# Attention outputs and decayed keys transposed by DMAs in place of TensorE, in a hybrid decoder block

## The edit

TensorE no longer transposes the decayed keys and the attention outputs, and VectorE no longer copies them from PSUM. SyncE, which only loaded tiles, now follows the same slots and items as the other engines and issues a transposing DMA for each: of `EX[:, 0:512]` in slot 19 of a group, and of `att_tm` when VectorE has normalised it. VectorE waits for the DMA of two outputs ago before it writes `att_tm` again. The intra-group product moves from slot 23 to 22, the state product and what follows it one or two slots later, `T_Q` one slot later. The loads of `x` tiles 8 to 31 are issued by GpSimd. The users of PSUM banks 0, 1, 2 and 4 are numbered anew without the transposes.

```diff
-T_Q = 7
+T_Q = 8
...
-T_KD = 21
-T_AT = 25
-T_SN = 23
-T_UP = 25
-T_CA = 25
-T_O = 28
-T_SQ = 29
-T_NS = 31
-T_RS = 32
+T_KD = 19
+T_AT = 24
+T_SN = 25
+T_UP = 26
+T_CA = 26
+T_O = 30
+T_SQ = 31
+T_NS = 33
+T_RS = 34
 T_M1 = 38
 T_OH = 40
-T_KM = 21
-T_A = 23
+T_A = 22
...  pe_attn
-        def tr(gs):
-            bank = ring("tr", gs)
-            pe.wait_ge(S["a_tm"], gs + 1)
-            for qi in range(2):
-                mm = pe.transpose(out=psb(bank)[:, qi * 128:(qi + 1) * 128], in_=att_tm[gs % 2][:, qi, :],
-                                  identity=ident[:])
-            mm.then_inc(S["a_tr"], 1)
...  kq_job
+            if x == 3 and h > 0:
+                pe.wait_ge(S["a_tm"], 8 * h)
...  pe_step
-        k = grp(j, s_, T_KD)
+        k = grp(j, s_, T_A)
         if k >= 0:
-            pe.wait_ge(S["h_ex"], k + 1)
+            pe.wait_ge(S["h_qe"], k + 1)
             if k >= 1:
                 pe.wait_ge(S["h_m1"], k)
-            for i in range(4):
-                t = pe.transpose(out=psb(7)[:, i * 128:(i + 1) * 128], in_=EX[:, i * 128:(i + 1) * 128],
-                                 identity=ident[:])
-            t.then_inc(S["h_kd"], 1)
-        k = grp(j, s_, T_A)
-        if k >= 0:
-            pe.wait_ge(S["h_qe"], k + 1)
-            pe.wait_ge(S["h_kdm"], k + 1)
...
         k = grp(j, s_, T_SN)
         if k >= 0:
             pe.wait_ge(S["h_vt"], k + 1)
-            pe.wait_ge(S["h_kdm"], k + 1)
+            pe.wait_ge(S["h_kdm"], 16 * k + 16)
...  dve_attn, evac
             dve.wait_ge(S["a_rden"], gs + 1)
+            if gs >= 2:
+                dve.wait_ge(S[f"a_att{gs % 2}"], 16 * (gs // 2))
             dve.tensor_tensor(out=att_tm[gs % 2], in0=O[:, :, 0:128],
...
-        def att_copy(gs):
-            h, s_ = gs // 8, gs % 8
-            dve.wait_ge(S["a_tr"], gs + 1)
-            dve.tensor_copy(out=attT[:, h, s_ * 256:(s_ + 1) * 256],
-                            in_=psb(RB[("tr", gs)])[:, 0:256]).then_inc(S["a_att"], 1)
...  dve_step
-        k = grp(j, s_, T_KM)
-        if k >= 0:
-            dve.wait_ge(S["h_kd"], k + 1)
-            dve.tensor_copy(out=kd_tm, in_=psb(7)[:, 0:512].rearrange("p (c k) -> p c k", c=4)).then_inc(S["h_kdm"], 1)
...  pool_attn
+                if 2 <= x < 26:
+                    pool.wait_ge(S["n_xn"], x - 1)
+                    pool.dma_start(out=xt[(x + 6) % 8], in_=x_seq[(x + 6) * 128:(x + 7) * 128, :]).then_inc(
+                        S[f"x2_in{(x + 6) % 8}"], 16)
...  SyncE
+        def att_block(gs):
+            sp.wait_ge(S["a_tm"], gs + 1)
+            sp.dma_start(out=attT[:, gs // 8, (gs % 8) * 256:(gs % 8 + 1) * 256].rearrange("p (c t) -> p c t", c=2),
+                         in_=att_tm[gs % 2].rearrange("p c d -> p (c d)"), transpose=True).then_inc(
+                             S[f"a_att{gs % 2}"], 16)
+
+        issued, muls, rows = 0, 0, 0
+        for h, kind, x in ITEMS:
+            if kind != "u":
+                if kind != "n" and x == 1 and h > 0:
+                    att_block(8 * h - 1)
+                yield
+                continue
+            if x == 0 and h + 1 < H:
+                sp.wait_ge(S["bt"], 2 * h + 2)
+                sp.dma_start(out=Btf, in_=btab_in[h + 1].rearrange("p a b -> p (a b)")).then_inc(S["bt_in"], 16)
+            if x - 1 in MASK_TR:
+                mask_rows(h, MASK_TR[x - 1])
+            if x - 3 in MASK_TR:
+                half = MASK_TR[x - 3]
+                sp.wait_ge(S["mk_out"], 16 * (6 * h + (2 if half == 0 else 6)))
+                rows = NM * h + (NM if half else 7)
+            if x in EVAC_AT:
+                att_block(8 * h + EVAC_AT[x])
+            if x - 2 in MUL_AT:
+                muls = NM * h + MUL_AT[x - 2] + 1
+            while issued < min(rows, muls + NCHUNK):
+                mask_load(issued)
+                issued += 1
+            yield
+        att_block(63)
+
+    def sp_step(sp, j, s_):
+        k = grp(j, s_, T_KD)
+        if k >= 0:
+            sp.wait_ge(S["h_ex"], k + 1)
+            if k >= 1:
+                sp.wait_ge(S["h_sn"], k)
+            sp.dma_start(out=kd_tm, in_=EX[:, 0:512], transpose=True).then_inc(S["h_kdm"], 16)
```

More of the change, by code:

```diff
@@ L102 @@
 SEMS = (
-    "a_att a_bm a_const a_exp a_mul a_pv a_qk a_rden a_tm a_tr ba_in0 ba_in1 bh_in0 bh_in1 bt bt_in c_d "
+    "a_bm a_const a_exp a_mul a_pv a_qk a_rden a_tm ba_in0 ba_in1 bh_in0 bh_in1 bt bt_in c_d "
     "c_e c_in const d_mm d_o f_aT f_g f_sg f_th f_u fd_in0 fd_in1 g0_in0 g0_in1 g1_in0 g1_in1 gB_in g_gm "
-    "g_m0 g_mT g_mm g_mtr g_sel g_top gq h_A h_AT h_L1 h_L2 h_S h_Sb h_b h_const h_eu h_ex h_kd h_kdm "
+    "g_m0 g_mT g_mm g_mtr g_sel g_top gq h_A h_AT h_L1 h_L2 h_S h_Sb h_b h_const h_eu h_ex h_kdm "
     "h_m1 h_nk h_ns h_o h_oh h_qe h_qg h_rl h_rs h_s1 h_s2 h_s3 h_sg h_sm h_sn h_sq h_st h_te h_v h_vt "
@@ L110 @@
     "mk_in2 mk_in3 mk_in4 mk_in5 o_st0 o_st1 x1_st0 x1_st1 x1_st2 x1r_in0 x1r_in1 x_in0 x_in1 x_in2 x_in3 "
-    "x_in4 x_in5 x_in6 x_in7 xres_in0 xres_in1 xres_in2 "
[1 row of a table added]
 ).split()
@@ L302, in build_program @@
     H_COST = [0.0] * NSLOT
-    for t_, n_, c_ in ((T_Z, 4, 0.43), (T_V, 4, 0.45), (T_Q, 2, 0.44), (T_G, 2, 0.44), (T_KD, 1, 0.4), (T_SN, 1, 0.25),
+    for t_, n_, c_ in ((T_Z, 4, 0.43), (T_V, 4, 0.45), (T_Q, 2, 0.44), (T_G, 2, 0.44), (T_A, 1, 0.15), (T_SN, 1, 0.25),
                        (T_O, 1, 0.25), (T_NS, 1, 0.12)):
@@ L378, in build_program @@
     EVAC_AT = {FIRST[s_] + PVLAG: s_ - 1 for s_ in range(1, 8)}
-    TR_AT = {FIRST[s_] + PVLAG + 2: s_ - 1 for s_ in range(1, 8)}
-    COPY_AT = {FIRST[s_] + PVLAG + 3: s_ - 1 for s_ in range(1, 8)}
     def pv_units(x):
@@ L394, in build_program @@
             users.append(("u", 72 * h_ + x_))
-            if x_ in TR_AT:
-                users.append(("tr", 8 * h_ + TR_AT[x_]))
             if x_ in MASK_TR:
@@ L402, in build_program @@
                 FOUR.add(users[-1])
-            if x_ == 2 and h_ > 0:
-                users.append(("tr", 8 * h_ - 1))
-    users.append(("tr", 63))
     RB, LAST, seen = {}, {}, {0: None, 1: None, 2: None, 4: None}
@@ L443, in ring @@
                     pe.wait_ge(S["v_out"], 8 * (i0 // 20) + JOBS[i0 % 20][1] + 1)
-                elif k0 == "tr":
-                    pe.wait_ge(S["a_att"], i0 + 1)
                 elif k0 == "mt":
@@ L572, in pe_attn @@
                     pv(h, u)
-                if x in TR_AT:
-                    tr(8 * h + TR_AT[x])
                 if x in MASK_TR:
@@ L584, in pe_attn @@
                         pv(h - 1, ui)
-                if x == 2 and h > 0:
-                    tr(8 * h - 1)
                 if x == NPRE - 1:
@@ L593, in pe_attn @@
             pv(7, ui)
-        tr(63)
     def pe_step(pe, j, s_):
@@ L613, in pe_step @@
                 mm.then_inc(S["h_z"], 1)
-        k = grp(j, s_, T_KD)
-        if k >= 0:
-            pe.wait_ge(S["h_ex"], k + 1)
-            if k >= 1:
-                pe.wait_ge(S["h_m1"], k)
-            for i in range(4):
-                t = pe.transpose(out=psb(7)[:, i * 128:(i + 1) * 128], in_=EX[:, i * 128:(i + 1) * 128],
-                                 identity=ident[:])
-            t.then_inc(S["h_kd"], 1)
         k = grp(j, s_, T_A)
@@ L625, in pe_step @@
             pe.wait_ge(S["h_qe"], k + 1)
-            pe.wait_ge(S["h_kdm"], k + 1)
+            if k >= 1:
+                pe.wait_ge(S["h_m1"], k)
             for c in range(2):
@@ L726, in act_attn @@
                 if x < 32:
-                    act.wait_ge(S[f"x_in{x % 8}"], 16 * (x // 8 + 1))
+                    if x < 8:
+                        act.wait_ge(S[f"x_in{x}"], 16)
+                    else:
+                        act.wait_ge(S[f"x2_in{x % 8}"], 16 * (x // 8))
                     if x >= 1:
@@ L948, in dve_attn @@
                     evac(8 * h + EVAC_AT[x])
-                if x in COPY_AT:
-                    att_copy(8 * h + COPY_AT[x])
                 if x == 0:
@@ L961, in dve_attn @@
                     evac(8 * h - 1)
-                if x == 3 and h > 0:
-                    att_copy(8 * h - 1)
             if pend:
@@ L970, in dve_attn @@
         evac(63)
-        att_copy(63)
     def dve_step(dve, j, s_):
@@ L1181, in pool_main, with x_tile, sp_attn, mask_rows @@
         att.finish()
-    def sp_main(sp):
[L1185 to L1190, removed]
+    def x_tile(sp, ti):
+        sp.dma_start(out=xt[ti % 8], in_=x_seq[ti * 128:(ti + 1) * 128, :]).then_inc(S[f"x_in{ti % 8}"], 16)
+    def sp_attn(sp):
+        def mask_rows(h, half):
+            sp.wait_ge(S["g_mT"], 2 * h + half + 1)
+            for t_ in range(2, 4) if half == 0 else range(4, 8):
+                r0 = 66 * h + MROW[t_]
+                q0 = (t_ - 2 - 2 * half) * 256
+                sp.dma_start(out=mask_d[r0:r0 + 2 * t_ + 1, :],
+                             in_=mask_out[0:2 * t_ + 1, q0:q0 + 256]).then_inc(S["mk_out"], 16)
+        def mask_load(c):
+            s_, m = CHUNKS[c % NM]
```

(39 more changed lines are left out.)

## The program it belongs to

```python
h = rmsnorm(x, attn_norm_g)
hq, hf, hi, hg, aq, ak, av, gl = jnp.split(h @ w_in, IN_SPLITS, axis=-1)

# recurrence, chunks of 64 tokens: q_, k_, v_, log f
b = jnp.cumsum(lf_, axis=2)
o = einsum(q_ * exp(b), state) + einsum(attn_with_decay, v_)
k_dec = k_ * exp(b_last - b)
new_state = exp(b_last) * state + einsum('bhsk,bhsv->bhkv', k_dec, v_)
y_hg = (rmsnorm(o, out_gain) * silu(g)) @ w_branch_hg

# attention: own block of 256 (causal) and the top 3 past blocks by q . mean(k)
p = softmax([logits_own, logits_selected] + t5_bias)
y_at = (p_own @ v_own + p_past @ v_past) @ w_branch_attn

x = x + (sigmoid(gl0) * y_hg + sigmoid(gl1) * y_at) @ w_out
h2 = rmsnorm(x, ffn_norm_g)
x = x + (silu(h2 @ w_ffn_gate) * (h2 @ w_ffn_up)) @ w_ffn_down
```

## Where the time went without the edit

| | |
|---|---|
| median of 3 runs | 1937.88 us (1937.82 to 1992.77) |
| the profiled execution's own time | 1936.18 us |
| its span, slowest core | 1934.6 us (cores: 1927.4 to 1934.6) |
| mean granted TensorE clock | 0.982 on that core |
| busy: TensorE, its weight loads | 1778.7 us (92%), 1135.8 us (59%) |
| busy: VectorE, ScalarE, GpSimd | 1105.9 (57%), 1030.6 (53%), 435.2 us (22%) |
| chain that ended last, by engine | PE 72%, DVE 8%, issue 8%, ACT 6%, POOL 3%, DMA 2% |

### Its profile

How to read it: one execution, slowest core, us unless ns; L and a number is a source line. 1 busy time by engine, 2 the same in 40 slices (tenths; PEclk the granted TensorE clock), 3 DMA queues, 4 the chain that set the end, 5 groups by cost and what they waited for, 6 DMA issues and landing times.

```text
span 1934.6 us, 44943 instructions; the slowest of 8 cores (1927.4 to 1934.6 us)
## 1 busy us (share of the span) xinstructions
PE 1778.7 (92%) x15069; PEld 1135.8 (59%) x15232; DVE 1105.9 (57%) x2476; ACT 1030.6 (53%) x2012; POOL 435.2 (22%) x662
## 2 busy tenths in 40 slices
PE   4678999989999989989899898999998999999999
PEld 3457767757678577577686684444444444444444
DVE  3767877778788687677787782111154333333111
ACT  5987777778778777787787782111143111111000
POOL 3432222213223213123222232333131111110000
PEclk9989999999999999999999998999999999999999
DMA  9402212113125023022122225332195775430332
GB/s 251 146 23 59 55 23 64 41 32 71 25 48 79 2 61 66 15 61 52 32 55 42 45 58 82 44 44 27 18 267 147 95 85 53 42 33 12 109 114 104
DMA packets 138685, 129.66 MB, mean 67 GB/s; under 512 B 70528, under 2 KB 111584, under 8 KB 138464
## 3 DMA queue, kind: packets, MB, share of 16 engines
q0 software_dynamic: 79472, 42.48, 17.4%
q1 hardware_dynamic: 58992, 84.30, 15.2%
HBM read 152.19 MB, written 17.02 MB: 87 GB/s over the span
## 4 chain that ended last, share of the span: by engine, by line
PE 72%; DVE 8%; issue 8%; ACT 6%; POOL 3%; DMA 2%; DVEq 0%; ACTq 0%; SPq 0%; another core or an unknown queue 0%; POOLq 0%
PE ps L1438 8%; PE ps L1419 8%; PE ps L1414 8%; PE ps L471 5%; PE ps L496 5%; PE ps L611 4%; PE ps L551 4%; PE ps L665 4%; PE ps L1241 3%; PE ps L1237 3%; PE ps L1250 3%; PE ps L1245 3%; PE ps L477 2%; PE ps L520 2%; PE ps L680 2%
## 5 line engine op out<-in xcount | busy, mean ns | idle before, releaser
L741 ACT ACTIVATE arena<-ps 128x512 bf16<-128x512 f32 (+1 forms) x560 | 307.6, 590 | 52.1 <-PE ps L524 45.6
L551 PE MATMUL ps<-arena 128*128 128x129 bf16 x2240 | 219.6, 222 | 12.3 <-DVE arena L899 9.9
L551 PEld LDWEIGHTS ps<-arena 128*128 128x128 bf16 x2240 | 168.7, 99 | 34.8 <-issue 19.9
L1448 ACT ACTIVATE arena<-ps 128x512 f32<-128x512 f32 x88 | 52.4, 597 | 247.5 <-PE ps L1414 247.5
L899 DVE TENSOR_TENSOR arena<-arena 128x1024 bf16<-128x1024 bf16 x216 | 166.1, 769 | 17.6 <-ACT arena L741 15.9
L520 PE MATMUL ps<-arena 128*128 128x256 bf16 x576 | 156.7, 274 | 20.9 <-ACT arena L741 8.9
L1414 PE MATMUL ps<-hT,arena 128*128 128x512 bf16 x692 | 166.6, 381 | 4.0 <-DVE ohgT L1459 3.3
L1109 POOL TENSOR_SCALAR arena<-arena 128x128 bf16<-128x128 f32 x256 | 110.9, 449 | 258.2 <-DVE arena L996 225.9
L1419 PE MATMUL ps<-hT,arena 128*128 128x512 bf16 x688 | 164.8, 379 | 0.8
L1114 POOL TENSOR_TENSOR arena<-arena 128x512 f32<-128x512 f32 x64 | 93.4, 1460 | 244.3 <-DVE arena L1015 238.5
L1455 DVE SCALAR_TENSOR_TENSOR arena<-arena,ps 128x512 f32<-128x512 f32 x88 | 60.5, 688 | 153.5 <-ACT arena L1448 153.5
(11 more groups left out here) (187 smaller groups left out, 3497.7 us busy)
## 6 DMA issues: line engine op xcount, KB each, us to landing
arena<-mask_d SPq DMA_DIRECT2D x216, 128.0 KB, 3.2
arena<-w_in POOLq DMA_DIRECT2D x72, 256.0 KB, 6.4
attT<-x_seq SPq DMA_DIRECT2D x16, 512.0 KB, 6.6
ohgT<-x_seq SPq DMA_DIRECT2D x16, 512.0 KB, 7.4
hT<-x_seq SPq DMA_DIRECT2D x16, 512.0 KB, 10.2
out<-hT SPq DMA_DIRECT2D x16, 512.0 KB, 8.9
hT<-out SPq DMA_DIRECT2D x32, 256.0 KB, 2.8
out<-hT SPq DMA_DIRECT2D x32, 256.0 KB, 2.0
```

What stands on the lines that cost most here:

```text
L551: mm = pe.matmul(O[:, qi * 130:qi * 130 + 129], P[:, c:c + 128], Vaug[:, 2 * n + r_, 0:129], start=(n == 0 and r_ == 0 and qi == 0), stop= ...
L741: act.activation(out=PT[u % 6][:, 0:w], in_=PS[RB[("u", u)]][:, 0:w], func=AF.Exp).then_inc(S["a_exp"], 1)
```

## Expected

TensorE was taken to bound the woven stretch until about 1150 us: 1937.9 less 52.6 (transposes and idle time) and 2.7 (QK waits) gives 1882.6 us; 15 us given back makes about 1898 us, range 1872 to 1945.

## Measured

The kernel now needs 2.4% more time.

| kernel | median | ratio to before, 95% interval |
|---|---|---|
| before | 1938.22 us (1937.82 to 1992.77) | |
| changed | 1983.78 us (1979.46 to 1987.68) | 1.0235 [1.0201, 1.0269] |

The account below looks back on a forecast made before the run.

Parts of the forecast that it names:

- TensorE bounds the woven stretch, so what leaves it comes off the end: Until about 1150 us, TensorE busy 370.68 of 400 us: time taken from it shortens the end, less what turns into waits.
- The value of the removed work, 55 us: On TensorE: transposes of lines 620 and 560 with idle time before them, 52.6 us, plus QK's copy waits, 2.7 us.
- The keys' DMA has 4.9 us (seven slots of 0.88 us less the exponential) and lands in 3.8 us, so it just fits: Between exponential (slot 18) and state matmuls (slot 25): 4.9 us of room against 3.8 us, taken from same-size mask loads.
- 15 us given back for new waits (some 25 groups waiting 0.6 us): Allowance for key DMAs late behind mask loads and for new waits where removed transposes had filled gaps: 15 us.
- The rival that the prediction named, 64 groups waiting 1.6 us and an end at 1985 us: State matmuls wait for slow or queued key DMAs, 102 us in all; slower by over 2% was given 0.14.
- Attention outputs hidden until the merge, x tiles free, no cost after 1150 us: Attention DMAs hidden, x tiles from GpSimd touch only the first 80 us and count zero, work after 1150 us unchanged.

## Review

### Why the prediction was wrong

The main cause first. In half of the groups the state product stands in TensorE's queue before the keys' transposing DMA has landed, and the whole engine stands with it: 60.9 us in 32 waits. With the product reading untransposed keys and the same DMAs still running, the kernel took 1915.5 us against 1983.8, so this wait, with what follows it, costs 68 us; without it the change would have been a gain of 22 us on 1937.2 us. On the slowest cores the stretch in which the two streams are woven together is 62.6 us longer with the wait: TensorE is idle for 41.2 us more (other idle times shrink from 83.7 to 64.0 us while it stands for the keys) and busy for 21.3 us more, the larger part of it by a lower clock. The rest is 3 us at the start and the distance of the profiled executions from the medians.

**TensorE bounds the woven stretch, so what leaves it comes off the end.** Right. With the wait gone, TensorE's busy time in the woven stretch went from 942.6 to 915.3 us and the stretch from 1024.9 to 999.0.

**The value of the removed work, 55 us: the term was oversized by two.** The prediction took the transposes at their busy time and the idle time around them. The busy column of the two groups gave 42.8 us, 137 ns apiece for the attention ones. Between a kernel that had the attention transposes (before, with the later slots) and one without (keys on TensorE, attention outputs by DMA), the stretch's busy time differed by 945.9 - 936.6 = 9.3 us for 126 fewer recorded matmuls, 74 ns each; 384 at that price are 28 us, and 27.3 us is what went with both parts. These are single cores. By the medians of the six cores without missing records, 943.5 us with all the transposes in the stretch and 920.1 us without them and without the wait, those 366 transposes were worth 64 ns each. A group's busy time runs to the end of its last matmul, and the next line's matmuls have begun by then. In the timeline below four matmuls of line 543 are busy for 0.39 us, and the next line starts after 0.23. The other 12.5 us were idle times ahead of the transposes or for their copies; they moved to the neighbours instead of vanishing (82.3 us idle in the stretch before, 83.7 without transposes and without the DMA wait). So the gain without any wait for a key DMA was 22 us, not 55.

**The keys' DMA has 4.9 us (seven slots of 0.88 us less the exponential) and lands in 3.8 us, so it just fits: the step that failed.** Two things in it were wrong and one was missing.

- The window. The slots order each engine's own work, they don't hold the engines in step. In the run whose product waited for no DMA, the product started 1.6 to 9.3 us after the exponential's end, with a median of 3.5 us over the 64 groups and under 3.1 us in 19 of them. An average slot length says nothing of the groups in which TensorE runs ahead.
- The DMA. The landing time of 3.8 us, taken from mask loads, was longer than the median one (3.1 us from the start of the issue to landing, 2.4 at least). But it reached 7.5, and a late start comes on top: from the exponential's end to landing the median was 4.1 us. SyncE, which waits and issues in order, is taken for 1.16 us by each attention transpose. In 24 of the 64 groups the issue began over 0.3 us after the exponential's end, and those groups hold 42.7 of the 60.9 us. With the attention transposes back on TensorE it was 12 groups and 13.9 of 41.9 us.
- Other traffic. In 11 groups two or more of GpSimd's weight loads (256 KB each, the same 72 in both kernels) were on their way together with the keys' DMA. It landed in 5.4 us there (median), against 2.6 us in the 43 groups with none, and those 11 groups hold 29.0 of the 60.9 us. On each of the other cores it was 8 to 10 groups, 4.8 to 5.3 us and 11 to 21 us of waits. Late starts and these weight loads overlap in four groups; together they hold 55.5 of the 60.9 us. That the weight loads are the cause is not shown: no run moved them.

The Trainium skill, page "DMA: Bandwidth & Descriptors", section "Latency and other measured facts", gives 261 GB/s as the effective rate of a DMA transpose with a non-contiguous middle dimension; for the keys' 128 KB that is 0.5 us, as an estimate. This case's shortest landing was 2.4 us, and 2.3 us for the attention outputs of half the bytes, so the size is not what decides here.

The group with the longest wait shows a late start and the other traffic (timeline of the changed kernel; start, us, engine, line):

```profile
916.00 0.54 POOL L1108 DMA_DIRECT2D arena<-w_in  x1
916.52 0.55 POOL L1098 DMA_DIRECT2D arena<-w_in  x1
...
917.97 1.29 ACT L790 ACTIVATE arena<-arena 128x1280 bf16<-128x1280 f32 x1
...
918.57 1.44 SPq L1174 DMA_TRANSPOSE attT<-arena  x1
...
919.70 0.39 PE L543 MATMUL ps<-arena 128*128 128x129 bf16 x4
...
919.93 0.59 PE L590 MATMUL ps<-hT,arena 128*128 128x512 bf16 x2
...
919.77 0.60 POOL L1053 DMA_DIRECT2D arena<-w_in  x1
...
920.13 0.50 SPq L1168 DMA_DIRECT2D arena<-mask_d  x1
...
921.12 1.93 SPq L1210 DMA_TRANSPOSE arena<-arena  x1
...
922.45 0.39 PE L543 MATMUL ps<-arena 128*128 128x129 bf16 x4
...
928.62 0.58 PE L611 MATMUL ps<-arena 128*128 128x128 bf16 x4 [5.78 <-DMA arena<-arena]
...
929.43 0.64 PE L543 MATMUL ps<-arena 128*128 128x129 bf16 x4
```

The exponential ends at 919.26. SyncE is then still issuing an attention transpose, and after it a mask load; it begins on the keys at 921.12, 1.9 us after the exponential's end, and needs 1.93 us for it. The DMA lands 7.4 us after that start; four weight loads of GpSimd (three of them above) are on their way meanwhile, and from 922.0 to 928.6 the DMA engines are busy for 98% of the time (second line of the next fence). TensorE has nothing left ahead of the state product after 922.8 and starts it at 928.62.

**15 us given back for new waits (some 25 groups waiting 0.6 us): mis-sized; it was 61.** The rival that the prediction named, 64 groups waiting 1.6 us and an end at 1985 us, came out nearly to the microsecond, but not in that form: 32 groups waited 1.9 us on average, the gain that it was set against was half as large, and the clock added to it. The match of the number is luck.

**Left out of the sum: the clock.** After 9 of the 32 waits, the four longest (4.1 to 5.8 us) among them, TensorE's granted clock was 0.50 when it resumed or within 1.2 us of it. The group above, busy us and granted clock (the number ahead of the DMA share) by stretch:

```profile
915.00:922.00 7.00, 6.72 (x87) 5.37 (x85) 6.13 (x14) 5.80 (x11) 3.33 (x6) 1.00 0.81 74
922.00:928.60 6.60, 0.85 (x12) 0.65 (x10) 0.74 (x2) 2.09 (x4) 0.00 (x0) 0.90 0.98 144
928.60:934.00 5.40, 5.38 (x36) 4.48 (x37) 4.37 (x11) 2.89 (x5) 1.40 (x4) 0.50 0.01 3
935.00:945.00 10.00, 10.00 (x116) 7.47 (x115) 4.76 (x12) 6.25 (x14) 1.40 (x2) 1.00 0.04 9
```

Before the wait the granted clock is 1.00 (2.4 GHz), after it 0.50 (1.2 GHz) for 5.4 us: four matmuls of line 543 are busy for 0.64 us where it was 0.39. Over the woven stretch the busy time is 936.7 us with the waits and 915.3 without, for nearly the same recorded matmuls (10497 and 10412). With the waits TensorE was busy at the lower clock for 45 us of the stretch, without them for 15 us, so some 15 of these 21 us are the slower clock's, and the missing records leave room for the rest. With the records that the page before lacks, it is also why TensorE's busy time read the same before and after.

**Attention outputs hidden until the merge, x tiles free, no cost after 1150 us:** nearly right for the attention DMA by itself (with it and the x tiles alone the kernel took 1920.5 us against 1937.2; only the last output's DMA is waited for, 3.7 us once at the start of the merge), and right for the x tiles as far as seen. Not foreseen was that the attention DMA delays the keys' DMA behind it: taking it out of the changed kernel made it 7 us faster, with TensorE doing more.

**The later slots:** no part of the loss that shows; the kernel before with them took 1938.5 us against 1937.2.

Still open: why the first PV product starts 6.6 us later (3.5 us later without the wait; at 150.5 us, as before, with the keys on TensorE, so it goes with the keys' part), and how much of a late landing is the mask loads, how much GpSimd's weight loads and how much the transposing itself; no run took either kind of load away.

### What to carry to other kernels

Before work moves from the bounding engine to a DMA, take the window from the trace group by group, from the producer's end to the consumer's start, and compare its short end with the DMA's long end plus the wait in its issuer's queue: here the product came a median 3.5 us after the producer's end where it didn't wait, the data 4.1 us after it, and half of the groups waited. Look for the long end where other queues load at the same time: with two or more weight loads under way the same DMA took 5.4 us in place of 2.6. An in-order engine turns each late landing into its own idle time, and in this kernel the longest waits had a stretch at half clock behind them, so the worst of these DMAs (5.8 us idle, then 5.4 us at half speed, which is 2.7 us of work) cost as much as over a hundred transposes. Price what is removed by how far the next instruction starts after it (some 65 to 75 ns for a transpose here), not by its busy time.

The Trainium skill, page "DMA: Bandwidth & Descriptors", section "Rules for kernel authors", says to issue a DMA early, compute, and wait on its semaphore late. The runs agree on both sides: the attention outputs, wanted only at the merge, gained 17 us together with the x tiles; the wait for the keys, wanted 3.5 us later, cost 68. Waiting later was not free either: two slots more brought the wait down by 34 us and opened one of 77 us on a PSUM bank.

### What the runs showed of the hardware

- A transposing DMA keeps SyncE's sequencer for 1.18 us (median; 128x512 bf16) and 1.16 us (128x256): of these two sizes the smaller takes hardly less. From the start of the issue to landing: 2.4 / 3.1 / 7.5 us and 2.3 / 2.8 / 9.4 us (least, median, most).
- It moves its bytes in small packets. SyncE's queue had 108784 packets in the changed kernel and 90352 without the attention transposes: 18432 for 64 DMAs, 288 each. Without the keys' it had 73968: 34816 for 64, 544 each, which for 128 KB are 241 bytes a packet.
- The 128x512 one landed in 2.6 us (median) with none of GpSimd's 256 KB weight loads on their way and in 5.4 us with two or more.
- With TensorE waiting for no key DMA, the 128 DMAs cost it next to nothing: its idle time in the woven stretch was 83.7 us with them and 82.3 in the kernel before.
- One wait of 5.8 us was followed by 5.4 us at a granted clock of 0.50 though TensorE was busy all along; 23 of the 32 waits, all of them 3.0 us or shorter, had no such stretch behind them.
